# Weight tiles side by side at the entry of a product, a third pair of split buffers, tail rows in their own memory, and the inverse root from broadcast sums

### What does this kernel compute?

```python
for l in range(2):
    m = (silu_c @ w_mod[l] + b_mod[l])              # 6 x 1024 columns: sh1, sc1, gt1, sh2, sc2, gt2
    h = rms_norm(x, g_pre_mix[l]) * (1.0 + sc1) + sh1
    y, yc = token_mixer(h, hc, p, ...)              # h @ w_in, four mixers, @ w_out
    x = x + gt1 * rms_norm(y, g_post_mix[l])
    h = rms_norm(x, g_pre_mlp[l]) * (1.0 + sc2) + sh2
    x = x + gt2 * rms_norm(sq_relu_mlp(h, w_mlp1[l], w_mlp2[l]), g_post_mlp[l])
    # layer 0 does the same for the 256 context tokens (xc, hc); layer 1 only for their keys and values

def rms_norm(x, g):
    return x * lax.rsqrt(jnp.mean(x * x, axis=-1) + 1e-6) * g

def sq_relu_mlp(h, w1, w2):
    return jnp.square(jax.nn.relu(h @ w1)) @ w2     # hidden width 4096
```

### Which lines change?

- `product` takes several tiles at once where the activations come part by part: for each part it runs all of these tiles. Two at layer 0's input and at the start of every one of the four MLP groups, three at layer 1's input.
- There is a third pair of split buffers. At the input it serves tile 2; in the MLP the tiles take the pairs in the order 0, 1, 2 four times and then 0, 1, 0, 1. GpSimd makes the rounded part of the first three tiles of a group, where it made that of two.
- The two tail rows go to memory of their own, ahead of the MLP's slabs, and no longer through the ring. Both are multiplied ahead of the token sums.
- The inverse root from broadcast sums is taken over all 768 (512) columns: ScalarE roots them from PSUM to PSUM, VectorE inverts them there. Picking, reduction and the second spreading are gone for these norms.

```diff
+SPARE = 2
+IN_SLOT = (0, 1, SPARE) + tuple((n - 3) % 2 for n in range(3, NZ))
+MLP_SLOT = (0, 1, SPARE) * 4 + (0, 1, 0, 1)
+MLP_AFTER = (None,) * 3 + tuple(n - 3 for n in range(3, 14)) + (12, 13)
+POOL_HI = 3
...
-                stream(wmod_d, (MOD_FROM[l] + MOD_MIX) * SLOTS, MOD_TAIL * SLOTS)
+                for x in range(2):
+                    sp.wait_ge(s_y[x], answered(l, STEPS))
+                for k in range(MOD_TAIL * SLOTS):
+                    sp.dma_start(tail_slabs[k], wmod_d[(MOD_FROM[l] + MOD_MIX) * SLOTS + k, :, :]
+                                 ).then_inc(s_mod[2 + k // SLOTS], 16)
...
+            def in_splits(l):
+
+                for n in range(NZ):
+                    if n < 2:
+                        pool.wait_ge(s_tile[2 + n], TILES * l + 1)
+                    elif n == 2:
+                        pool.wait_ge(s_modmm, next_done(1) if l else MOD_FIRST)
+                    else:
+                        m = n - 3 if n < 5 else n - 2
+                        pool.wait_ge(s_tile[m % SLOTS], TILES * l + m // SLOTS + 2)
+                    split(n % SLOTS, F_IN[l] + n // SLOTS, IN_SLOT[n])
...
+            def mlp_splits(l):
+
+                done = TILES * l + T_MLP + 1
+                with pool.Fori(0, FFG) as i:
+                    ch.enter(i, POOL_HI)
+                    for n in range(2 * KT):
+                        q, slot = n % SLOTS, MLP_SLOT[n]
+                        src = slab[:, q * SLAB:(q + 1) * SLAB]
+                        if n < POOL_HI:
+                            if slot == SPARE:
+                                pool.wait_ge(s_modmm, tail_done(l, 1))
+                            pool.wait_ge(s_slab[q], (i * 4 + (F_MLP[l] + 1)) * 16)
+                            pool.wait_ge(s_tile[3 if slot == SPARE else 2 + n], i * 4 + (done - (1 if slot == SPARE else 0)))
+                            pool.sem_inc(s_sawslab, 1)
+                            ch.link(pool.tensor_copy(whi[slot], src))
+                        else:
+                            pool.wait_ge(s_whi, i * (2 * KT - POOL_HI) + ((2 * KT - POOL_HI) * FFG * l + n - POOL_HI + 1))
+                        pool.tensor_tensor(wlo[slot], src, whi[slot], ALU.subtract).then_inc(s_used[q], 1)
+                    ch.leave(FFG)
...
             def root(n, nb):
-                act.wait_ge(s_ssq, n + 1)
-                nc_.activation(rcol[:, 0:nb], ps[:, NS:NS + nb] if narrow(n) else rcol[:, 0:nb], ACT.Sqrt,
-                               scale=1.0 / DM,
-                               bias=eps[:, 0:1]).then_inc(s_rt, 1)
+                if narrow(n):
+                    act.wait_ge(s_ssq, narrow_to(n))
+                    to, of = rcol[:, 0:nb], ps[:, NS:NS + nb]
+                else:
+                    act.wait_ge(s_acc, n + 1)
+                    to, of = ps[:, RS:RS + nb * P], ps[:, SUMS:SUMS + nb * P]
+                nc_.activation(to, of, ACT.Sqrt, scale=1.0 / DM, bias=eps[:, 0:1]).then_inc(s_rt, 1)
...
             def inverse(n, t):
-                if not narrow(n):
-                    token_sums(n, t)
                 dve.wait_ge(s_rt, n + 1 + gn_roots(n))
-                V.reciprocal(rcol[:, 0:t // P], rcol[:, 0:t // P]).then_inc(s_rec, 1)
+                r = rcol[:, 0:t // P] if narrow(n) else rs[:, 0:t]
+                V.reciprocal(r, r).then_inc(s_rec, 1)
...
                 if ready is None:
+                    (o, q, slot, fill), = tiles
+                    pe.wait_ge(s_used[q], fill + 2)
                     for a, b in spans:
                         for k in range(KT):
-                            ins = part(k, a, b)
+                            ins = part(o, slot, k, a, b)
+                    ins.then_inc(s_tile[q], 1)
                 else:
                     for k in range(KT):
                         pe.wait_ge(ready[0], ready[1] + k)
-                        for a, b in spans:
-                            ins = part(k, a, b)
-                return ins
+                        for o, q, slot, fill in tiles:
+                            if k == 0:
+                                pe.wait_ge(s_used[q], fill + 2)
+                            for a, b in spans:
+                                ins = part(o, slot, k, a, b)
+                            if k == KT - 1:
+                                ins.then_inc(s_tile[q], 1)
...
+                first = 2 if l < LAST else 3
+                pe.wait_ge(s_ev, 1 + 60 * l)
+                product(pre_hi[0], pre_lo, t, (s_hlo, 16 * l + 1),
+                        *((in_bank(l, n), n, IN_SLOT[n], fills[0]) for n in range(first)))
+                for n in range(first, QUERY):
+                    win_tile(n, t)
...
                 ssq(l, 1)
-                ring_row(1)
+                for n in range(MOD_TAIL):
+                    tail_row(l, n)
                 tile_sums(l, 2, 0, KT)
-                ring_row(4)
-                spread_root(l, 2)
                 pe.wait_ge(s_modrow, MOD_FROM[l] + MOD_REST)
                 mod_columns(tail_rows, 2, COL_TAIL)
 
                 with pe.Fori(0, FFG) as i:
+                    pe.wait_ge(s_ev, 1 + i * KT + (60 * l + NZ + KT))
+                    product(pre_hi[2], pre_lo, t, (s_hlo, 16 * l + 9),
+                            *((k * 1024, k, MLP_SLOT[k], i * 4 + fills[0]) for k in range(2)))
+                    for k in range(2, KT):
+                        pe.wait_ge(s_ev, 1 + i * KT + (60 * l + NZ + KT + k - 1))
+                        product(pre_hi[2], pre_lo, t, None,
+                                ((k % 2) * 1024, k % SLOTS, MLP_SLOT[k], i * 4 + (fills[0] + k // SLOTS)))
```

More of the change, by code:

```diff
@@ L47 @@
 PER_LAYER = (NZ + KT + 2 * FFG * KT) // SLOTS
-F_IN = (0, MOD_REST + PER_LAYER + MOD_NEXT)
+F_IN = (0, MOD_MIX + PER_LAYER + MOD_NEXT)
 F_NEXT = F_IN[1] - MOD_NEXT
@@ L51 @@
 F_OUT = tuple(f + MOD_MIX for f in F_REST)
-F_TAIL = tuple(f + KT // SLOTS for f in F_OUT)
-F_MLP = tuple(f + MOD_TAIL for f in F_TAIL)
+F_MLP = tuple(f + KT // SLOTS for f in F_OUT)
 T_OUT = NZ // SLOTS
@@ L107 @@
 FLAT = F_WORK + WORK
-W_HI, W_LO, W_SPLIT = 0, KT * TOK, 14336
+W_HI, W_LO, W_SPARE, W_SPLIT = 0, KT * TOK, 12288, 14336
 def backbone(nc, xT_d, cT_d, pcol_d, constf_d, constm_d, rope_d, wmask_d, wmod_d, win_d, wout_d, w1_d, w2_d,
@@ L156, in backbone @@
             [work[:, 2 * KT * TOK + k * SLAB:2 * KT * TOK + (k + 1) * SLAB] for k in range(2)]
+        tail_slabs = [work[:, KT * TOK + k * SLAB:KT * TOK + (k + 1) * SLAB] for k in range(MOD_TAIL * SLOTS)]
         next_row = zT[:, 2 * KT * TOK:2 * KT * TOK + 2048]
@@ L197, in backbone @@
         wlo = [wparts[:, (2 + q) * SLAB:(3 + q) * SLAB] for q in range(2)]
+        wspare = parts("wspare", "work", W_SPARE, 2 * SLAB)
+        whi.append(wspare[:, 0:SLAB])
+        wlo.append(wspare[:, SLAB:2 * SLAB])
         part_hi, part_lo, part_h, part_mlp = (
@@ L369, in summed, with tail_done, next_done @@
             return s_xup, (KT - len(ADDED)) * n + sum(j not in ADDED for j in range(k + 1))
+        def tail_done(l, n):
+            return MOD_FIRST + (MOD_TAIL + MOD_NEXT) * l + n + 1
+        def next_done(n):
+            return MOD_FIRST + MOD_TAIL + n + 1
         def nblocks(l):
@@ L397, in narrow, with narrow_to, in_bank @@
             return n == 0 or n % 2 == 1
+        def narrow_to(n):
+            return sum(narrow(m) for m in range(n + 1))
+        def in_bank(l, n):
+            return 512 if l == LAST and n == 2 else n % 2 * 1024
         def streams(l):
@@ L515, in _ @@
                     for k in range(2 * SLOTS):
+                        if k == 6:
+                            sp.wait_ge(s_tile[3], 1 + TILES * l + T_MLP + 4 * (FFG - 1) + 3)
                         sp.dma_start(early_next[k], wmod_d[(l + 1) * NMOD + k, :, :]).then_inc(s_mod[k // SLOTS], 16)
@@ L530, in _, with split @@
                 pool.sem_inc(first, 1)
-            def split(q, fill, tile, hi_done=None):
+            def split(q, fill, slot):
                 src = slab[:, q * SLAB:(q + 1) * SLAB]
[L535 to L555, removed]
+                pool.wait_ge(s_slab[q], (fill + 1) * 16)
@@ new lines, in out_splits @@
+            def out_splits(l):
+                for n in range(KT):
+                    m = NZ + n - 2
+                    pool.wait_ge(s_tile[m % SLOTS], TILES * l + m // SLOTS + 2)
+                    split(n % SLOTS, F_OUT[l] + n // SLOTS, n % 2)
+            def mlp_splits(l):
[11 more added lines that the diff above has]
+                            pool.sem_inc(s_sawslab, 1)
+                            ch.link(pool.tensor_copy(whi[slot], src))
+                        else:
+                            pool.wait_ge(s_whi, i * (2 * KT - POOL_HI) + ((2 * KT - POOL_HI) * FFG * l + n - POOL_HI + 1))
+                        pool.tensor_tensor(wlo[slot], src, whi[slot], ALU.subtract).then_inc(s_used[q], 1)
+                    ch.leave(FFG)
@@ L577, in _ @@
                     sum_squares(0, 0)
```

(74 more changed lines are left out.)

### What did one profiled run look like?

How to read it: one execution, slowest core, us unless ns; L and a number is a source line. 1 busy time by engine, 2 the same in 40 slices (tenths; PEclk the granted TensorE clock), 3 DMA queues, 4 the chain that set the end, 5 groups by cost and what they waited for, 6 DMA issues and landing times.

```text
span 2330.6 us, 44926 instructions
## 1 busy us (share of the span) xinstructions
PE 2163.9 (93%) x19332; PEld 1757.4 (75%) x19332; DVE 959.5 (41%) x1446; ACT 672.2 (29%) x1186; POOL 804.2 (35%) x566
## 2 busy tenths in 40 slices
PE   5999899989888999999999899989979988999997
PEld 3888477658776888888888569847759866888886
DVE  3002355476644622314142420335476646452452
ACT  3110366632412211111021221046642323221221
POOL 3333343032143223232322443235214144444444
PEclk9999999979999999999999889999989999999998
DMA  7221200110023122222223232120120023333331
GB/s 267 83 72 55 73 1 2 65 69 4 27 67 102 53 64 63 63 63 63 63 63 135 92 107 65 46 73 2 44 89 4 13 90 119 99 92 97 92 97 63
DMA packets 45432, 163.23 MB, mean 70 GB/s; under 512 B 5504, under 2 KB 5504, under 8 KB 45024
## 3 DMA queue, kind: packets, MB, share of 16 engines
q1 hardware_dynamic: 44480, 158.29, 21.1%
q0 software_dynamic: 800, 2.69, 0.3%
HBM read 158.86 MB, written 2.10 MB: 69 GB/s over the span
## 4 chain that ended last, share of the span: by engine, by line
PE 83%; DVE 8%; ACT 5%; issue 2%; POOL 1%; DMA 1%; SPq 0%; ACTq 0%; DVEq 0%; POOLq 0%
PE ps L1489 78%; PE ps L1806 3%; DVE part_h L1092 1%; DVE hT L1085 1%; ACT flat L798 1%; POOL xT L572 1%; DMA flat<-wmod_dram 1%; DVE part_h L1358 0%; PE ps L2074 0%; DVE flat L1473 0%; POOL flat L562 0%; ACT flat L812 0%; ACT hT L812 0%; DVE flat L1286 0%; DVE flat L1338 0%
## 5 line engine op out<-in xcount | busy, mean ns | idle before, releaser
L1489 PE MATMUL ps<-part_hi,wparts 128*128 128x512 f32 (+1 forms) x3072 | 822.0, 354 | 22.5 <-DVE part_h L1092 9.4
L1489 PEld LDWEIGHTS ps<-part_hi,wparts 128*128 128x128 f32 x3072 | 546.1, 190 | 114.0 <-DVE part_h L1092 12.5
L543 POOL TENSOR_TENSOR wparts<-flat,wparts 128x1024 fp32r<-128x1024 f32 x184 | 446.1, 2425 | 523.9 <-ACT wparts L1007 518.2
L1489 PE MATMUL ps<-part_h,wparts 128*128 128x512 f32 (+1 forms) x1536 | 542.2, 353 | 0.0
L1489 PE MATMUL ps<-flat 64*64 64x32 f32 (+8 forms) x8200 | 419.6, 256 | 28.7 <-DVE flat L1303 11.0
L1489 PE MATMUL ps<-part_mlp,wparts 128*128 128x512 f32 (+1 forms) x1536 | 414.2, 357 | 15.4 <-DVE part_h L1092 8.5
L1489 PEld LDWEIGHTS ps<-flat 64*64 64x64 f32 (+4 forms) x8200 | 321.2, 141 | 114.9 <-issue 76.2
L1489 PEld LDWEIGHTS ps<-part_h,wparts 128*128 128x128 f32 x1536 | 294.4, 192 | 39.4 <-issue 1.4
L1007 ACT ACTIVATE wparts<-flat 128x1024 fp32r<-128x1024 f32 x112 | 118.8, 1061 | 697.1 <-PE ps L1489 697.1
L1489 PEld LDWEIGHTS ps<-part_mlp,wparts 128*128 128x128 f32 x1536 | 274.9, 190 | 58.5 <-POOL wparts L543 11.4
L1489 PE MATMUL ps<-part_lo,wparts 128*128 128x512 f32 (+1 forms) x768 | 272.2, 354 | 0.0
(11 more groups left out here) (209 smaller groups left out, 2057.7 us busy)
## 6 DMA issues: line engine op xcount, KB each, us to landing
flat<-w_dram SPq DMA_DIRECT2D x128, 512.0 KB, 3.6
flat<-wmod_dram SPq DMA_DIRECT2D x88, 512.0 KB, 5.7
flat<-win_dram SPq DMA_DIRECT2D x40, 512.0 KB, 3.6
flat<-wout_dram SPq DMA_DIRECT2D x16, 512.0 KB, 3.6
hT<-wmod_dram SPq DMA_DIRECT2D x8, 512.0 KB, 7.4
xT<-xT_dram SPq DMA_DIRECT2D x8, 384.0 KB, 6.4
flat<-rope_dram SPq DMA_DIRECT2D x2, 1024.0 KB, 5.5
out_dram<-xT SPq DMA_DIRECT2D x8, 256.0 KB, 2.0
```

The costliest lines, as they stand in the source:

```text
L543: pool.tensor_tensor(wlo[q % 2], src, whi[q % 2], ALU.subtract).then_inc(s_used[q], 1)
L1489: return pe.matmul(out, lhsT, rhs, start=start, stop=stop)
```

### What were the times without the change?

| | before |
|---|---|
| time, median of 3 runs | 2332.16 us |
| time of the profiled execution | 2332.44 us |
| its span | 2330.6 us |
| granted TensorE clock, mean | 0.972 |
| busy: PE (TensorE matmul) | 2163.9 us, 93% |
| busy: PEld (weight load) | 1757.4 us, 75% |
| busy: DVE (VectorE) | 959.5 us, 41% |
| busy: POOL (GpSimd) | 804.2 us, 35% |
| busy: ACT (ScalarE) | 672.2 us, 29% |
| chain that ended last, on PE | 83% |
| PE waiting for the split of weights (POOL L543) | 10.9 us in 3 waits |
| PE waiting for parts of h (DVE L1092) | 17.9 us in 16 waits |

### What was expected?

It took TensorE as busy 93% of the span, waiting for producers where the change acts. Entries gain 25 us, after reciprocal and cold-start costs; six MLP group boundaries cost 17: net 8 us faster, 2324 us, range 2315 to 2335.

### What happened to the run time?

The edit hardly moved the run time (+0.34%).

The kernel with the change takes 2340.06 us (median of 20 runs, 2332.27 to 2348.23), the one before 2332.29 us (20 runs, 2328.49 to 2336.72). The ratio is 1.0034, 95% interval 1.0027 to 1.0042: 8 us slower, where 8 us faster was forecast.

What follows compares the result with a forecast made beforehand.

Steps and rivals of the forecast that it cites:

- six gaps at 17 us: MLP loop: tile 1's split, wanted after one part of tile 0, stalls TensorE about 2.8 us at six group boundaries.
- the way to the other side: Strongest case against: each MLP gap also lowers the clock, 3 us more apiece, ending at 2338 us; slower was given 0.13.
- its 2324 us: Whole kernel: the predicted time, net 8 us faster, range 2315 to 2335 us; faster by over 0.2% was given 0.62.
- the entries at half rate: Product entries, in the slower case: run at half rate, which with 3 us more per gap ends at 2338 us.
- The entries, said to give 25 us: Layer inputs and MLPs: 7, 9, 10 and 6 us earlier, less 5 us for the reciprocal and 2 for cold TensorE.
- The reciprocal: Norms: 768 columns take some 5 us; with the wide root 1 to 2 us longer than the old path, three times.
- The tail rows out of the ring: MLP entries: weights are loaded and split before h is ready; layer 1's 6.9 us wait for the split goes.

### Why was the prediction wrong?

The main cause of the loss: at the start of the second, third and fourth MLP group of each layer TensorE stands still and then runs on at half clock. Two tiles are taken part by part there, although all parts of h are long ready, and the second of them needs weights that GpSimd can split only when the last tile of the group before is done. The three groups between the first and the last back branch take 30.9 us more than before in the two layers together. With tiles 0 and 1 taken one after the other again, and the program moved so that the loop's back branch is short, the kernel took 2315.8 us against 2331.6 before; with the joint tiles kept but the pairs taken in an order that frees tile 1's pair a tile earlier, also with the short branch, 2312.35 us.

**The step that failed: six gaps at 17 us.** The prediction said that tile 1's split, wanted after one part of tile 0, stalls TensorE about 2.8 us at six group boundaries, 17 us in all. The idle time is just that, 17.3 us. What was mis-sized is what a gap costs. Behind each of the six the granted clock fell to 1.2 GHz for some microseconds, and the same matmuls kept TensorE busy 15.4 us longer, 13.7 us of it by the granted clock. (The 30.9 us are less than the sum of the two, since 2.0 us of other waits in layer 1's loop went.)

The prediction had seen the lowered clock and put it into the way to the other side, at 3 us for each gap and 2338 us in all. It measured 2.3 to 2.6 us a gap, and 2340.06 us. That these two times lie so close is luck: six times 3 us on top of its 2324 us make 2342 before anything is added for the entries at half rate, so 2338 does not come out of its own terms. The cost belonged into the sum, since the trace of before already shows the low level beside such gaps: TensorE waited 4.1 and 1.9 us for parts of h at layer 0's MLP entry, and from 750 to 761 us the granted clock was 0.53. The low clock does not come with every gap: with the long branch taken away, but the split waited for as before, it came behind three of the six, the loops were at 1.00 and 0.99 of the clock, and that kernel took 2335.3 us.

**The releaser in layer 0 was another.** The prediction named the split for all six gaps. In layer 1 it is the split (9.0 us, three waits). In layer 0 TensorE's queue was held by the loop's back branch, 4.3 to 4.8 us where it takes 0.21 us before, while blocks of the program were brought again; 2.5 to 2.9 us of it stand open behind the last matmul. Moving the loop by 96 instructions made the branch 0.2 us, and then the split held TensorE 2.63 us in the same place, so that the loop stayed 11 us longer than before. Freeing the pair earlier alone left the branch, and 412.8 us for the loop. Only both edits together brought back 401.4 us, where the kernel before has 400.6. Each of two holds hid the other, and taking one away gave back little of layer 0's loss.

**The entries, said to give 25 us, gave some 20.** The row sums behind layer 0's input came 7.1 us earlier, where 7 were forecast. That is in part luck: in the traces of the five kernels of the experiments, where these input tiles are joint too, they came only 2.3 to 5.7 us earlier. From the first small matmuls behind the mixer to the first back branch of the MLP loop layer 0 gained 6.4 us, where 10 were forecast, and layer 1 gained 3.9, where 6 were. Layer 1's input, from the last back branch of layer 0 to the row sums, gave 2.9 us of the 9 forecast: three tiles end together there, the fourth needs a pair that is split only then, TensorE waits for that split until 1361.1 us, and the clock is lowered behind this gap too. TensorE stands no shorter there than before, 5.1 us ahead of the first part and 2.3 us for that split, against 6.3 us for parts of h. The prediction counted the split of the tile behind the joint ones nowhere.

These four make 20.3 us. Layer 0's mixer took 3.7 us less in this trace, 3.2 of them in one piece of 232 matmuls, the same in both kernels: 37.3 us at a granted clock of 0.91 before, 34.1 us at 1.00 after. In the traces of the experiments this mixer takes 3.1 to 5.4 us less than in the one trace of the kernel before; whether the change has a part in that stays open. The kernel with the pairs in the other order and the short branch, 19.3 us faster than the one before, has 17.7 us from the four and the same 3.7 us from the mixer in its trace.

**The reciprocal was right.** 4.97 us for 768 columns, against some 5 us read off two narrow ones; from the last sum to the first normed tile layer 0's MLP entry takes 5.9 us after (731.28 to 737.19) and 4.2 us before (742.28 to 746.49), 1.7 us longer, where 1 to 2 us were forecast. The tail rows out of the ring were right too: the wait of 6.9 us for weights at layer 1's MLP entry is gone. In its place TensorE waits 4.1 us there for the first part of h.

Not settled: why the clock falls behind some gaps of 2.5 to 3 us and not behind others of the same length.

### What carries over to other kernels?

When two tiles are set side by side to hide a producer that is slow only once, look at every later turn of the same loop: the second tile's buffer is now wanted a whole tile earlier, and the order of the buffers has to free it then, and with it whatever else is loaded into those buffers. Price a gap in a busy TensorE stretch at its length plus what a lowered clock may take behind it, here 2.3 to 2.6 us beside 2.9. When a wait goes and the time stays, look for a second hold of the same length under it before the theory is dropped.

### What did the runs show of the hardware?

A loop's back branch can cost microseconds by the place of the loop in the program. Layer 0's MLP loop has about 1,570 instructions on TensorE. In the kernel before it was repeated three times with no block of the program brought; after the change, with two instructions less in the loop but another start, 9 blocks of 16 KB were brought in each turn and the branch took 4.3 to 4.8 us; moved by 96 instructions it was again repeated without one, with a branch of 0.2 us.

The Trainium skill's page "Runtime: NRT & Kernel Launch", section "Instruction fetch mechanics", gives TensorE room for 2048 instructions, refilled in blocks of 256. It says that a taken branch whose target lies outside the current window of two pages has to fetch the target page before execution goes on. The trace agrees with the room as far as it goes, since 1,570 instructions were repeated without a fetch, and with the wait, since the branch is long where blocks are brought again. It does not agree with the two pages: by the Trainium skill's 256 instructions to a block the start of the loop lies some six blocks behind its end (an estimate), and before the change that branch took 0.21 us and nothing was brought. By the same figure a loop of this length touches seven or eight blocks, depending on its start (an estimate); that this is what decides was not measured here.

The granted clock fell to its lower level behind a single idle stretch of 2.5 to 3.0 us, in all six places of the profile after the change and for some microseconds each time, though TensorE worked some 88 to 140 us without a break between them. With only the program moved, stretches of 2.6 to 3.0 us stood in the same six places, and it fell behind three of them.
